# Decoder trunk on eight cores: ScalarE copies the differential accumulators out of PSUM, norm chain placed later, pooling parts and GpSimd pieces rearranged

## The chip, the cores and the metric

The kernel runs on the 8 cores of one Trainium2 chip. Each core computes one sequence of the batch of 8, with the same program and no exchange. The time is the device time of the slowest core in microseconds (us). Engine names: TensorE (PE), VectorE (DVE), ScalarE (ACT), GpSimd (POOL), SyncE (SP).

## What is computed

Two layers, each of which mixes tokens in three branches, then runs an expert mixer and a gated embedding. Cut to what the change touches:

```python
h = rms_norm(x, attn_norm_g[l]);  proj = h @ w_in[l]          # D = 1024, S = 2048
u_pool, dq, dk, dv, fq, fk, fv, fz, gz = split(proj)
y_pool = pool_mixer(u_pool)             # 4 groups of 128 channels, windows 2/4/8/16, minus identity, then a matrix
# differential attention, 4 heads: q, k RMS-normed over 64, rotary on 16 dims, causal softmax
a = softmax(q1 k1 / 8) - lam * softmax(q2 k2 / 8)
o_diff = rms_norm(a @ dv, diff_subln_g[l]) * (1 - lam_init)
# forgetting attention, 8 heads: q, k RMS-normed, logits + (F_t - F_s), F = cumsum(log sigmoid)
y_fox = softmax(fq fk / 8 + F_t - F_s) @ fv
x = x + (sum over branches of sigmoid(gate) * (y @ w_branch)) @ w_out[l]
x = x + moe(x);  x = x + sigmoid(rms_norm(x) @ W_g) * (p[l] @ W_p)
```

## The kernel before, in words

Each layer is a row of stages: norm and transpose of x, attention with pooling, branches and gates, output projection, experts, embedding. The change lies in the attention stage alone (`attention_pe`, `attention_act`, `attention_dve`, `attention_pool`).

**Units and steps.** Attention has 8 units, one after the other: units 0 to 3 are one differential head each (36 steps), units 4 to 7 two forgetting heads each (40 steps), 304 steps in all, numbered n. A differential unit has 8 query tiles T of 256 queries; tile T takes T+1 steps of 256 keys. It ends at step 0, 2, 5, 9, 14, 20, 27 and 35 of the unit. A forgetting unit has 4 tiles of 512 queries.

**The order is written out by hand.** All engines walk the same numbers n. In iteration n TensorE issues the scores of step n+1 (L806, L817), then jobs (below), then the value products of step n-1 (L864, L871). ScalarE takes the exponential of step n (L833, L835, L840, L842). The value products of a tile add up in PSUM banks 4 and 5, of which there is one set: the first value product of the next tile (`m == 0` in `value_pe`) waits for `o_free` of the tile before, which `out_dve` gives with its second L902. Two iterations after a tile's last step (`tile_end(n - 2)`) VectorE runs `out_dve`: reciprocal of the row sums (L889), times lambda (L893), first half scaled (L896), the second added (L902, twice), squares summed (L909, twice). L889, L896 and L902 read PSUM. GpSimd then makes the reciprocal root (L931, L933), and VectorE scales (L940).

**Jobs between scores and values.** While unit u runs, the q, k, v projections of unit u+1 are made in 32 parts of 4 matmuls (L674), spread over the unit. VectorE copies each pair of parts out (L688, L690 or L692, `raw_dve`). Four tiles make a group; its norm chain is: square on ScalarE (L699), sum on VectorE (L709), reciprocal root on ScalarE (L717, L719), scaling on VectorE (L726), gains and rotary on GpSimd (`gain_pool`, L744 to L750, or L736 in units 4 to 7), transposes on TensorE (job K, L783), copy on VectorE (L788). Pooling is 16 more pieces of work (g, q): projection (job U, L584), copy by ScalarE (L604), a halo copy, g+1 shifted sums and a difference on VectorE (L619, L629, L640), matrix (job W, L593), scaling by ScalarE (L599). Finished outputs are transposed too (job Y, L948, copied by L953). All jobs take PSUM banks 6 and 7 in turn, so a job waits until the last but one has been copied out. `decay_v_pool` on GpSimd multiplies the values of a forgetting unit with decays before their tile starts (L774, up to 2080 elements a row).

Of the kernel before, what the change touches and what calls it, by code (L numbers as in the profile page):

```python
# [58 lines left out]
def emit(nc, NL, layer0, table):  # L59
# [38 lines left out]
    with es:  # L98
# [22 lines left out]
        TBQ = [xb(20608 + 1024 * i, 1024) for i in range(2)]  # L121
        SQ = xb(22656, 1024)
# [125 lines left out]
        def qsl(q):  # L248
# [22 lines left out]
        s_mm, e_act, av_mm, o_rl, o_a, o_free, o_ss, o_eps, o_rs, y_dve, y_tp, y_copy = (  # L271
            sig(n) for n in ("s_mm", "e_act", "av_mm", "o_rl", "o_a", "o_free", "o_ss", "o_eps", "o_rs", "y_dve", "y_tp", "y_copy"))
# [20 lines left out]
        POOL_PARTS = [divmod(n, 4) for n in range(16)]  # L293

# [25 lines left out]
        def fill_parts():  # L320
            placed = spread(proj_parts(0), -LEAD, START[0] + EDGE)
            for u in range(7):
                parts = proj_parts(u + 1)
                if u >= 4:
                    for at, two in zip((26, 16, 6), reversed(pool_parts(3 * (u - 4), 3 * (u - 3)))):
                        parts[at:at] = two
                placed += spread(parts, START[u] + EDGE, START[u + 1] + EDGE)
            tail = [part for two in pool_parts(9, 16) for part in two]
            return placed + spread(tail, START[7] + EDGE, STEPS - 9)
# [7 lines left out]
        K_AT = {n + 9: v for n, v in GROUPS_AT.items() if v}  # L337
        W_AT = {n + 5: v for n, v in U_AT.items() if v}
        Y_AT = {START[u] + i: (u, g) for u in UNITS for i, g in (((8, 0), (15, 1), (26, 2)) if u < 4 else ((8, 0), (17, 1), (29, 2)))}
        Y_AT.update({START[u] + 5: (u - 1, 3) for u in UNITS if u})  # L340
# [387 lines left out]
        def gain_pool(e, li, u, g):  # L728
# [33 lines left out]
        def decay_v_pool(e, li, u, q):  # L762
            n = 4 * (u - 4) + q - 2
            if n >= 0:
                e.wait_ge(*av_mm.at(li, 4 + n // 4, FLAST[n % 4]))
            e.wait_ge(*p_raw.at(li, u, 4 * q + 3))
            if u == 4 and q == 0:
                e.wait_ge(*decay_act.at(li))
                e.wait_ge(*ones_pool.at(li, 3))
            if u == 5 and q == 0:  # L770
                e.wait_ge(*ones_pool.at(li, 4))
            for T in (2 * q, 2 * q + 1):
                n = 2 * T + 2
                ins = e.tensor_tensor(VP[T % 4][:, 0:n], Vf[u % 2][:, 0:n], decay[:, u - 4, 0:n, :, T].unsqueeze(3).to_broadcast([128, n, 2, 65]), ALU.mult)  # L774
            ins.then_inc(*vp_pool.up(li, u, q))
# [73 lines left out]
        def value_pe(e, li, u, i):  # L849
# [4 lines left out]
            if m == 0 and prev_tile(u, T):  # L854
                e.wait_ge(*o_free.at(li, *prev_tile(u, T)))
# [25 lines left out]

        def out_dve(e, li, u, T):
            if u < 4:
                O = PSa[:, 4:6, 0:258].rearrange("p j (a c) -> p j a c", a=2)
                rl = sm[:, 32:36].rearrange("p (j a) -> p j a", j=2)
                e.wait_ge(*av_mm.at(li, u, DLAST[T]))
                if prev_tile(u, T):
                    e.wait_ge(*o_free.at(li, *prev_tile(u, T)))
# [14 lines left out]
                ins.then_inc(*o_free.up(li, u, T))  # L903
                e.wait_ge(*o_free.at(li, u, T))
# [10 lines left out]
            e.wait_ge(*(o_free.at(li, pu, pT)))  # L915
# [62 lines left out]
        def attention_act(e, li):  # L978
            for n in SPAN:
# [15 lines left out]
                for g, q in U_AT.get(n - 1, []):  # L995
                    pool_u_act(e, li, g, q)

        def attention_dve(e, li):
            x_region_free(e, li)
            for n in SPAN:  # L1000
                if n == -LEAD:
                    forget_logit_dve(e, li)
                if tile_end(n - 2) is not None:
# [5 lines left out]
                for u, g in K_AT.get(n, []):  # L1009
                    qk_dve(e, li, u, g)  # L1010
                if n in Y_AT:
                    yT_dve(e, li, *Y_AT[n])
                for u, t in RAW_AT.get(n, []):
                    raw_dve(e, li, u, t)
# [17 lines left out]
        def attention_pool(e, li):  # L1032
# [19 lines left out]
            for n in SPAN:  # L1052
                u, i = FLAT[n] if n >= 0 else (-1, -1)
                if i == 1:
                    if u < 7:
                        weights_convert(e, li, u)
                    if u in (3, 4):
                        e.wait_ge(*av_mm.at(li, u - 1, nsteps(u - 1) - 1))
                        e.memset(Vf[(u + 1) % 2][:, :, :, 64:65], 1.0).then_inc(*ones_pool.up(li, u))
                if tile_end(n - 2) is not None and tile_end(n - 2)[0] < 4:  # L1060
                    subnorm_pool(e, li, *tile_end(n - 2))
# [8 lines left out]
                if i == 22 and u in (5, 6):  # L1070
                    pooling_load(e, li, u - 3)
# [755 lines left out]
```

## Time and profile before

| | us |
|---|---|
| median of 3 runs | 2995.09 |
| lowest, highest | 2994.24, 3193.27 |
| profiled execution, its own time | 3007.7 |
| span of its slowest core (core 0) | 3006.0 |
| shortest core span (core 3) | 2967.3 |

| engine, core 0 | busy us | share |
|---|---|---|
| TensorE matmul | 2484.1 | 83% |
| VectorE | 1553.6 | 52% |
| ScalarE | 1209.7 | 40% |
| GpSimd | 887.7 | 30% |

The profile is one execution on one core; "a <- b" after an idle time names what ended it. The differential units of the first layer run from 97.8 to 392.8 us, its forgetting units from there to about 669 us; those of the second layer from 1593.9 to 1888 and from there to about 2164 us. The times of the two layers' attention add up to about 1140 us of the 3006.

### The profile page before, as it was taken

To read this page: it belongs to the slowest core of one execution; us is meant where nothing else is said; L and a number is where in the kernel's file an instruction comes from. 1 tells how busy PE (TensorE), PEld (TensorE's weight loads), DVE (VectorE), ACT (ScalarE), POOL (GpSimd) and SP (SyncE) were. 2 spreads that over 40 slices of the span, in tenths; PEclk is the share of its full clock that TensorE was granted. 3 is DMA by queue.
4 is the path that set the end of the run, shared out by engine and by line. 5 is a ranking of instruction groups with operands and counts; after the bars stand their busy time and mean duration, and the time that the engine had idled before them with its cause. 6 is when DMAs were issued, how large, how long until landed. Compare 5 with 4: busy or idle time off the path is not lost.

```text
span 3006.0 us, 52290 instructions; the slowest of 8 cores (2967.3 to 3006.0 us)
## 1 busy us (share of the span) xinstructions
PE 2484.1 (83%) x17665; PEld 1310.3 (44%) x17857; DVE 1553.6 (52%) x2952; ACT 1209.7 (40%) x1705; POOL 887.7 (30%) x1037
## 2 busy tenths in 40 slices
PE   4788888868899579996667888887799995899967
PEld 3455545533344334443344555554344443444433
DVE  4666655563354723333756666555535455333356
ACT  5355556651112422122554555666521233222233
POOL 4333344431101222212433443444211112222141
PEclk9899999989999789998999999999899997999989
DMA  7444455724533276567353333344263433666473
GB/s 156 54 54 54 54 54 57 89 26 83 89 40 39 73 217 203 197 183 177 86 131 54 54 54 54 54 64 82 26 121 55 46 50 124 207 199 203 152 189 126
DMA packets 212351, 302.78 MB, mean 101 GB/s; under 512 B 154992, under 2 KB 163712, under 8 KB 203392
## 3 DMA queue, kind: packets, MB, share of 16 engines
q0 software_dynamic: 179008, 215.53, 39.7%
q1 hardware_dynamic: 33088, 83.90, 7.8%
q8 instruction: 153, 2.51, 0.3%
q14 instruction: 102, 0.84, 0.1%
HBM read 340.57 MB, written 104.96 MB: 148 GB/s over the span
## 4 chain that ended last, share of the span: by engine, by line
PE 63%; DVE 12%; issue 10%; DMA 7%; ACT 4%; POOL 4%; DVEq 0%; ACTq 0%; POOLq 0%; SPq 0%
PE PSa L1129 10%; PE PSa L674 9%; PE PSa L1450 6%; PE PSa L1472 6%; PE PSa L1455 6%; PE PSa L1134 5%; PE PSa L1552 3%; DMA wsl<-w_branch 3%; PE PSa L864 3%; PE PSa L817 2%; DVE PR L629 2%; PE PSa L806 2%; PE PSa L1145 2%; PE PSa L871 2%; PE PSa L584 1%
## 5 line engine op out<-in xcount | busy, mean ns | idle before, releaser
L674 PE MATMUL PSa<-wsl,hT 128*128 128x384 bf16 x2048 | 434.3, 345 | 65.8 <-DVE x_sb L788 25.9
L1129 PE MATMUL PSa<-hT,wsl 128*128 128x512 bf16 x1504 | 370.7, 387 | 32.7 <-DMA wsl<-w_branch 28.6
L1161 ACT ACTIVATE TB<-PSa 128x512 bf16<-128x512 f32 x192 | 114.6, 597 | 471.5 <-PE PSa L1129 467.5
L833 ACT ACTIVATE x_sb<-PSa 128x1024 bf16<-128x1024 f32 x224 | 221.8, 1020 | 111.8 <-PE PSa L806 111.7
L674 PEld LDWEIGHTS PSa<-wsl,hT 128*128 128x128 bf16 x2048 | 180.7, 101 | 184.5 <-issue 113.8
L840 ACT ACTIVATE x_sb<-PSa 128x1024 bf16<-128x1024 f32 x224 | 225.3, 1023 | 70.7 <-PE PSa L817 64.9
L1129 PEld LDWEIGHTS PSa<-hT,wsl 128*128 128x128 bf16 x1536 | 151.9, 99 | 220.4 <-issue 46.7
L864 PE MATMUL PSa<-x_sb 128*128 128x129 bf16 x2176 | 180.4, 227 | 68.7 <-DVE x_sb L902 68.7
L688 DVE COPY TFa<-PSa 128x256 f32<-128x256 f32 x256 | 107.7, 421 | 243.0 <-PE PSa L674 242.9
L1497 DVE TENSOR_TENSOR TFa<-TFa,PSa 128x512 f32<-128x512 f32 x112 | 77.0, 687 | 282.6 <-PE PSa L1455 282.6
L1472 PE MATMUL PSa<-R,yT 128*128 128x512 bf16 x868 | 195.8, 384 | 8.1 <-DVE yT L1500 3.8
L864 PEld LDWEIGHTS PSa<-x_sb 128*128 128x128 bf16 x2176 | 146.2, 101 | 119.8 <-issue 101.1
L1134 PE MATMUL PSa<-yT,wsl 128*128 128x512 bf16 x754 | 197.8, 383 | 0.7
L1182 DVE TENSOR_TENSOR TB<-TB,PSa 128x512 bf16<-128x512 bf16 x128 | 88.0, 687 | 173.5 <-PE PSa L1134 169.8
L1109 POOL DMA_DIRECT2D wsl<-w_in x48 | 42.5, 886 | 445.5 <-PE PSa L1134 427.0
L1552 PE MATMUL PSa<-wsl,hT 128*128 128x512 bf16 x491 | 121.2, 388 | 46.5 <-ACT hT L460 45.8
L774 POOL TENSOR_TENSOR R<-x_sb 128x260 bf16<-128x260 f32 (+3 forms) x64 | 141.2, 2226 | 30.6 <-PE PSa L871 30.4
L736 POOL TENSOR_TENSOR x_sb<-TFa,qkg 128x1024 bf16<-128x1024 f32 x32 | 75.3, 2352 | 252.7 <-DVE TFa L726 252.7
L1483 ACT COPY TFa<-PSa 128x512 f32<-128x512 f32 x56 | 32.8, 585 | 283.9 <-PE PSa L1445 167.3
L871 PE MATMUL PSa<-R,x_sb 128*128 128x65 bf16 x2176 | 124.0, 197 | 16.1 <-DVE x_sb L921 8.4
L1472 PEld LDWEIGHTS PSa<-R,yT 128*128 128x128 bf16 x896 | 87.6, 99 | 112.7 <-issue 12.6
L1486 ACT ACTIVATE TFa<-PSa 128x512 f32<-128x512 f32 x112 | 66.9, 597 | 173.6 <-PE PSa L1450 173.5
(262 smaller groups left out, 4545.2 us busy)
## 6 DMA issues: line engine op xcount, KB each, us to landing
wgu_s<-moe_w_gu POOLq DMA_DIRECT2D x16, 2048.0 KB, 17.1
wsl<-w_in POOLq DMA_DIRECT2D x96, 256.0 KB, 5.6
y_s<-PR SPq DMA_DIRECT2D x38, 512.0 KB, 4.4
x_sb<-x SPq DMA_DIRECT2D x8, 2048.0 KB, 13.4
wdn_s<-moe_w_dn POOLq DMA_DIRECT2D x16, 1024.0 KB, 23.5
y_s<-yT SPq DMA_DIRECT2D x18, 512.0 KB, 3.5
h_s<-yT SPq DMA_DIRECT2D x32, 256.0 KB, 2.5
x_s<-x_sb SPq DMA_DIRECT2D x4, 2048.0 KB, 7.4
```

The costliest lines, as they stand in the source:

```text
L674: ins = e.matmul(bk[:, 0:384], hT[:, k, tsl(t)], wv[:, k, 0:384], start=(k == 0), stop=(k == 7))
L774: ins = e.tensor_tensor(VP[T % 4][:, 0:n], Vf[u % 2][:, 0:n], decay[:, u - 4, 0:n, :, T].unsqueeze(3).to_broadcast([128, n, 2, 65]), ALU.mult)
L833: e.activation(P, PSa[:, b0:b0 + 2, :].rearrange("p b c -> p (b c)"), AF.Exp, scale=0.125).then_inc(*e_act.up(li, u, i))
L840: e.activation(P, PSa[:, b0:b0 + 2, :].rearrange("p b c -> p (b c)"), AF.Exp, scale=0.125).then_inc(*e_act.up(li, u, i))
L864: ins = e.matmul(pb[4 + j][:, a * 129:(a + 1) * 129], P[:, at:at + 128], Vd[u % 2][:, kb, :], start=(kb == 0 and a == 0), stop=(kb == 2 * ...
L871: ins = e.matmul(pb[4 + a][:, j * 65:(j + 1) * 65], P[:, at:at + 128], VP[(2 * T + j // 2) % 4][:, m, a, :], start=(m == 0 and j == 0), st ...
L1129: ins = e.matmul(pb[bg], wv[:, k, :], hT[:, k, qsl(q)], start=(k == 0), stop=(k == 7))
L1134: ins = e.matmul(pb[bb], wv[:, 8 + k, :], yT[:, n * 4 + k, qsl(q)], start=(k == 0), stop=(k == 3))
L1450: ins = e.matmul(pb[2 * fc], wv[:, k, fc * 128:(fc + 1) * 128], hTs[j % 2][:, k, :], start=(k == 0), stop=(k == 7))
L1455: ins = e.matmul(pb[2 * fc + 1], wv[:, k, 256 + fc * 128:256 + (fc + 1) * 128], hTs[j % 2][:, k, :], start=(k == 0), stop=(k == 7))
L1472: ins = e.matmul(pb[4 + ix % 3], ACT4[j % 2][:, c, tt * 128:(tt + 1) * 128], WD[c // 2][:, c % 2, cg * 512:(cg + 1) * 512], start=(c == 0) ...
L1552: ins = e.matmul(pb[ba], hT[:, k, tsl(t)], wv[:, k, :], start=(k == 0), stop=(k == 7))
```

## The change

It does six things. (1) ScalarE copies the two accumulator banks of a differential tile to an SBUF buffer of two slots (`OS`), two iterations after the tile's last step, behind the exponential of that iteration. The next tile's first value product waits for this copy (`o_out`), and `out_dve` reads the copy; it runs one iteration later, behind the raw copies. (2) The norm chain of a group comes later: square 3 instead of 1 iterations after the group's last copy, sum 4 instead of 3, root 6 instead of 4, scaling and gains 6 instead of 5, K job 11 instead of 9. (3) The Y jobs of differential units come 2 iterations later, sub-norm scaling 5 instead of 3 after a tile's end. (4) VectorE does its copies in the order of the jobs. (5) Pooling: 3, 3, 4 and 6 pieces in units 4 to 7 instead of 3, 3, 3 and 7, the last six at fixed steps; its VectorE part 3 instead of 2 iterations after its U job, its W job 6 instead of 5. (6) GpSimd's long operations are cut: the gain of forgetting units in two halves, the decayed values in pieces of four key tiles.

```diff
+        OS = [xf(14416 + 1032 * i, 516).rearrange("p (j a c) -> p j a c", j=2, a=2) for i in range(2)]
...
+        POOL_FROM = (0, 3, 6, 10)
+        POOL_TAIL = (272, 276, 281, 285, 289, 293)
+        POOL_AMONG = {4: (6, 16, 26), 5: (6, 16, 26), 6: (4, 12, 20, 28)}
...
-        K_AT = {n + 9: v for n, v in GROUPS_AT.items() if v}
-        W_AT = {n + 5: v for n, v in U_AT.items() if v}
+        K_AT = {n + 11: v for n, v in GROUPS_AT.items() if v}
+        W_AT = {n + 6: v for n, v in U_AT.items() if v}
...
-                e.tensor_tensor(out.rearrange("p (t c) -> p t c", t=4), raw.rearrange("p (t c) -> p t c", t=4), qkg[1][:].unsqueeze(1).to_broadcast([128, 4, 256]), ALU.mult).then_inc(*p_qk.up(li, u, g))
+                for t in range(0, 4, 2):
+                    ins = e.tensor_tensor(out.rearrange("p (t c) -> p t c", t=4)[:, t:t + 2], raw.rearrange("p (t c) -> p t c", t=4)[:, t:t + 2], qkg[1][:].unsqueeze(1).to_broadcast([128, 2, 256]), ALU.mult)
+                ins.then_inc(*p_qk.up(li, u, g))
...
-                ins = e.tensor_tensor(VP[T % 4][:, 0:n], Vf[u % 2][:, 0:n], decay[:, u - 4, 0:n, :, T].unsqueeze(3).to_broadcast([128, n, 2, 65]), ALU.mult)
+                for a in range(0, n, 4):
+                    b = min(n, a + 4)
+                    ins = e.tensor_tensor(VP[T % 4][:, a:b], Vf[u % 2][:, a:b], decay[:, u - 4, a:b, :, T].unsqueeze(3).to_broadcast([128, b - a, 2, 65]), ALU.mult)
...
             if m == 0 and prev_tile(u, T):
-                e.wait_ge(*o_free.at(li, *prev_tile(u, T)))
+                e.wait_ge(*(o_out if prev_tile(u, T)[0] < 4 else o_free).at(li, *prev_tile(u, T)))
...
+        def out_act(e, li, u, T):
+            e.wait_ge(*av_mm.at(li, u, DLAST[T]))
+            n = 8 * u + T - 2
+            if n >= 0:
+                e.wait_ge(*o_dd.at(li, n // 8, n % 8))
+            e.copy(OS[T % 2].rearrange("p j a c -> p j (a c)"), PSa[:, 4:6, 0:258]).then_inc(*o_out.up(li, u, T))
...
-                O = PSa[:, 4:6, 0:258].rearrange("p j (a c) -> p j a c", a=2)
+                O = OS[T % 2]
...
-                e.wait_ge(*av_mm.at(li, u, DLAST[T]))
+                e.wait_ge(*o_out.at(li, u, T))
                 if prev_tile(u, T):
-                    e.wait_ge(*o_free.at(li, *prev_tile(u, T)))
+                    e.wait_ge(*o_dd.at(li, *prev_tile(u, T)))
...
-                for u, g in groups_at(n - 1):
+                if tile_end(n - 2) is not None and tile_end(n - 2)[0] < 4:
+                    out_act(e, li, *tile_end(n - 2))
+                for u, g in groups_at(n - 3):
                     square_act(e, li, u, g)
...
-                if tile_end(n - 2) is not None:
+                if tile_end(n - 2) is not None and tile_end(n - 2)[0] >= 4:
                     out_dve(e, li, *tile_end(n - 2))
...
-                for u, g in groups_at(n - 3):
+                if tile_end(n - 3) is not None and tile_end(n - 3)[0] < 4:
+                    out_dve(e, li, *tile_end(n - 3))
+                for u, g in groups_at(n - 4):
                     sum_dve(e, li, u, g)
-                for u, g in groups_at(n - 5):
+                for u, g in groups_at(n - 6):
                     norm_qk_dve(e, li, u, g)
...
-                for v, g in groups_at(n - 5):
+                for v, g in groups_at(n - 6):
                     gain_pool(e, li, v, g)
```

The first steps of unit 1 on ScalarE, before. `PSa` is PSUM, `x_sb` the region that holds the attention's buffers; L833 and L835 are exponentials, L699 the square of a group; the names behind "waits" are semaphores, `av_mm` that of the value products.

```order
L835 ACTIVATE x_sb<-PSa 128x2x384 [waits s_mm,av_mm] x2
L717 ACTIVATE sm<-sm,eps_t 128x16 [waits p_qn,p_sum]
L719 ACTIVATE sm<-sm 128x16 [waits p_rs]
L833 ACTIVATE x_sb<-PSa 128x1024 [waits s_mm,av_mm]
L835 ACTIVATE x_sb<-PSa 128x2x384 [waits s_mm,av_mm]
L833 ACTIVATE x_sb<-PSa 128x1024 [waits s_mm,av_mm] x2
L835 ACTIVATE x_sb<-PSa 128x2x384 [waits s_mm,av_mm]
```

The same steps in the changed kernel, whose lines are numbered a little higher.

```order
L845 ACTIVATE x_sb<-PSa 128x2x384 [waits s_mm,av_mm]
L843 ACTIVATE x_sb<-PSa 128x1024 [waits s_mm,av_mm]
L897 COPY x_sb<-PSa 128x516 [waits av_mm,o_dd]
L845 ACTIVATE x_sb<-PSa 128x2x384 [waits s_mm,av_mm]
L897 COPY x_sb<-PSa 128x516 [waits av_mm,o_dd]
L723 ACTIVATE sm<-sm,eps_t 128x16 [waits p_qn,p_sum]
L725 ACTIVATE sm<-sm 128x16 [waits p_rs]
L843 ACTIVATE x_sb<-PSa 128x1024 [waits s_mm,av_mm] x2
L897 COPY x_sb<-PSa 128x516 [waits av_mm,o_dd]
L845 ACTIVATE x_sb<-PSa 128x2x384 [waits s_mm,av_mm]
```

Behind the exponentials of steps 1, 2 and 4 of the unit now stands a copy of 516 elements, which waits for the value products of a tile's last step.

GpSimd at the start of unit 6, before: the end of unit 5 (L774 of 260 and 520 elements, two gains L736), the weight conversions of unit 6, and then its decayed values.

```order
L774 TENSOR_TENSOR R<-x_sb 128x260
L774 TENSOR_TENSOR R<-x_sb 128x520
L736 TENSOR_TENSOR x_sb<-TFa,qkg 128x1024 x2
L657 DMA wgu_s<-moe_w_gu 64x16384
L658 DMA wdn_s<-moe_w_dn 32x16384
L774 TENSOR_TENSOR R<-x_sb 128x780
L774 TENSOR_TENSOR R<-x_sb 128x1040
```

The same place in the changed kernel.

```order
L784 TENSOR_TENSOR R<-x_sb 128x520
L743 TENSOR_TENSOR x_sb<-TFa,qkg 128x512 x2
L663 DMA wgu_s<-moe_w_gu 64x16384
L664 DMA wdn_s<-moe_w_dn 32x16384
L784 TENSOR_TENSOR R<-x_sb 128x520
L784 TENSOR_TENSOR R<-x_sb 128x260
L784 TENSOR_TENSOR R<-x_sb 128x520 x2
L743 TENSOR_TENSOR x_sb<-TFa,qkg 128x512 x2
```

The second of the two gains has moved from ahead of the conversions and the values of 780 and 1040 elements to behind them, and these are four pieces now.

## Rows read from the trace of the kernel before

**Rows 1.** Span and mean granted clock of each core and die.

```profile
core 0: 3006.0 us, clock 0.942
core 3: 2967.3 us, clock 0.948
die 0 (median of its cores): 2986.5 us, clock 0.943
die 1 (median of its cores): 2979.3 us, clock 0.944
```

**Rows 2.** TensorE's waits, differential units of layer 1: us in total, times, longest.

```profile
PE PSa L864 <- DVE x_sb L902: 35.4, 24, 3.8
PE PSa L806 <- ACT x_sb L833: 6.2, 10, 1.0
PE PSa L674 <- DVE x_sb L692: 3.7, 3, 2.1
```

**Rows 3.** The same, differential units of layer 2 (1593.9 to 1888 us).

```profile
PE PSa L864 <- DVE x_sb L902: 33.3, 24, 4.0
```

**Rows 4.** Timeline around the third tile of unit 1: start, duration, instruction, idle before.

```profile
183.59 0.61 DVE L940 SCALAR_TENSOR_TENSOR x_sb<-x_sb,sm,subg 128x128 bf16<-128x128 f32 x2 [0.92 <-POOL sm L933]
185.13 0.61 DVE L902 SCALAR_TENSOR_TENSOR x_sb<-PSa,sm,x_sb 128x128 f32<-128x128 f32 x2 [0.17 <-DVE x_sb L896]
185.89 0.62 PE L864 MATMUL PSa<-x_sb 128*128 128x129 bf16 x8 [3.29 <-DVE x_sb L902]
...
191.30 1.48 PE L674 MATMUL PSa<-wsl,hT 128*128 128x384 bf16 x8
```

**Rows 5.** Stretches: length, busy us of PE, PEld, DVE, ACT, POOL, PEclk, DMA, GB/s.

```profile
171.10:241.50 70.40, 58.96 (x625) 37.13 (x624) 45.93 (x136) 39.27 (x48) 28.31 (x41) 0.98 0.55 65
118.90:187.10 68.20, 55.58 (x600) 34.65 (x598) 47.35 (x141) 37.37 (x46) 27.70 (x41) 1.00 0.47 49
187.10:190.50 3.40, 3.40 (x26) 2.14 (x23) 1.54 (x4) 2.97 (x3) 0.62 (x1) 0.50 0.42 48
255.40:262.20 6.80, 5.65 (x41) 3.78 (x42) 3.42 (x13) 2.99 (x3) 0.92 (x2) 0.50 0.69 77
630.90:637.70 6.80, 2.76 (x15) 1.30 (x15) 5.47 (x8) 3.00 (x4) 6.06 (x7) 0.50 0.68 12
```

**Rows 6.** Groups of ScalarE by shape: count, busy us, mean ns, idle before.

```profile
L833 ACT ACTIVATE x_sb<-PSa 128x1024 bf16<-128x1024 f32 x224 | 221.8, 1020 | 111.8 <-PE PSa L806 111.7
L604 ACT COPY PR<-PSa 128x512 f32<-128x512 f32 x32 | 18.7, 584 | 34.6 <-DVE PR L619 34.6
```

**Rows 7.** TensorE's waits, forgetting units of layer 1 (392.8 to 671 us).

```profile
PE PSa L674 <- DVE x_sb L788: 12.9, 3, 4.7
PE PSa L593 <- ACT PR L604: 9.3, 3, 8.2
PE PSa L674 <- DVE x_sb L692: 8.3, 8, 1.9
PE PSa L871 <- DVE x_sb L902: 2.3, 1, 2.3
```

**Rows 8.** The same, forgetting units of layer 2 (1888 to 2167 us).

```profile
PE PSa L674 <- DVE x_sb L788: 13.0, 3, 4.7
PE PSa L593 <- ACT PR L604: 9.5, 3, 8.2
```

**Rows 9.** Timeline in unit 7 of layer 1, VectorE and GpSimd.

```profile
622.63 9.84 DVE L629 TENSOR_TENSOR PR<-PR 128x527 f32<-128x527 f32 x3
...
624.05 7.86 POOL L774 TENSOR_TENSOR R<-x_sb 128x1820 bf16<-128x1820 f32 x2
```

**Rows 10.** Groups of GpSimd by shape.

```profile
L736 POOL TENSOR_TENSOR x_sb<-TFa,qkg 128x1024 bf16<-128x1024 f32 x32 | 75.3, 2352 | 252.7 <-DVE TFa L726 252.7
L774 POOL TENSOR_TENSOR R<-x_sb 128x1040 bf16<-128x1040 f32 x8 | 16.6, 2069 | 0.0
L774 POOL TENSOR_TENSOR R<-x_sb 128x520 bf16<-128x520 f32 x8 | 8.6, 1074 | 0.0
```

**Rows 11.** One line of VectorE each: durations in ns, minimum/median/maximum.

```profile
L909 DVE SCALAR_TENSOR_TENSOR x_sb<-x_sb x128: 284/292/1901, 103.2 to 1893.3; 128x128 f32<-128x128 f32 x128
L629 DVE TENSOR_TENSOR PR<-PR x80: 696/707/4358, 421.7 to 2156.7; 128x527 f32<-128x527 f32 x32, 128x526 f32<-128x526 f32 x24, 128x524 f32<-128x524 f32 x16, 128x520 f32<-128x520 f32 x8
```

**Rows 12.** Groups of VectorE by shape, differential units of layer 1.

```profile
L909 DVE SCALAR_TENSOR_TENSOR x_sb<-x_sb 128x128 f32<-128x128 f32 x62 | 25.8, 452 | 5.6 <-DVE x_sb L902 5.2
L896 DVE TENSOR_TENSOR x_sb<-PSa,sm 128x256 f32<-128x256 f32 x31 | 12.9, 416 | 0.2 <-issue 0.2
L902 DVE SCALAR_TENSOR_TENSOR x_sb<-PSa,sm,x_sb 128x128 f32<-128x128 f32 x62 | 18.9, 346 | 5.2 <-DVE x_sb L896 5.0
```

More of the change, by code:

```diff
@@ L270, in emit @@
         pwl_load = [sig("pwl_load%d" % i) for i in range(2)]
[L271 to L272 removed]
+        s_mm, e_act, av_mm, o_rl, o_a, o_out, o_free, o_dd, o_ss, o_eps, o_rs, y_dve, y_tp, y_copy = (
+            sig(n) for n in ("s_mm", "e_act", "av_mm", "o_rl", "o_a", "o_out", "o_free", "o_dd", "o_ss", "o_eps", "o_rs", "y_dve", "y_tp", "y_copy"))
         x_spill, x_back = [sig("x_spill%d" % i) for i in range(4)], [sig("x_back%d" % i) for i in range(4)]
@@ L324, in fill_parts @@
                 if u >= 4:
-                    for at, two in zip((26, 16, 6), reversed(pool_parts(3 * (u - 4), 3 * (u - 3)))):
+                    two_of = pool_parts(POOL_FROM[u - 4], POOL_FROM[u - 3])
+                    for at, two in zip(reversed(POOL_AMONG[u]), reversed(two_of)):
                         parts[at:at] = two
                 placed += spread(parts, START[u] + EDGE, START[u + 1] + EDGE)
-            tail = [part for two in pool_parts(9, 16) for part in two]
-            return placed + spread(tail, START[7] + EDGE, STEPS - 9)
+            for at, two in zip(POOL_TAIL, pool_parts(10, 16)):
+                placed += [(at, two[0]), (at + 1, two[1])]
+            return placed
         PARTS = {}
@@ L994, in attention_act @@
                     pool_w_act(e, li, g, q)
-                for g, q in U_AT.get(n - 1, []):
+                for g, q in U_AT.get(n - 2, []):
                     pool_u_act(e, li, g, q)
@@ L1008, in attention_dve @@
                     lambda_dve(e, li)
[L1009 to L1014, printed above, removed]
-                for u, g in groups_at(n - 3):
+                for job in step_jobs(n):
+                    if job[0] == "K":
+                        qk_dve(e, li, *job[1:])
+                    elif job[0] == "Y":
+                        yT_dve(e, li, *job[1:])
+                    elif job[0] == "P" and job[3]:
+                        raw_dve(e, li, *job[1:3])
+                if tile_end(n - 3) is not None and tile_end(n - 3)[0] < 4:
+                    out_dve(e, li, *tile_end(n - 3))
+                for u, g in groups_at(n - 4):
                     sum_dve(e, li, u, g)
-                for u, g in groups_at(n - 5):
+                for u, g in groups_at(n - 6):
                     norm_qk_dve(e, li, u, g)
@@ L1024, in attention_dve @@
                     pool_halo_dve(e, li, g, q)
-                for g, q in U_AT.get(n - 2, []):
+                for g, q in U_AT.get(n - 3, []):
                     pool_u_dve(e, li, g, q)
-                if tile_end(n - 3) is not None and tile_end(n - 3)[0] < 4:
-                    subnorm_dve(e, li, *tile_end(n - 3))
+                if tile_end(n - 5) is not None and tile_end(n - 5)[0] < 4:
+                    subnorm_dve(e, li, *tile_end(n - 5))
             out_dve(e, li, 7, 3)
@@ L1056, in attention_pool @@
                         weights_convert(e, li, u)
[L1057 to L1061, printed above, removed]
+                if (u, i) in ((3, 1), (4, 5)):
+                    e.wait_ge(*av_mm.at(li, u - 1, nsteps(u - 1) - 1))
+                    if u == 4:
+                        e.wait_ge(*o_dd.at(li, 3, 7))
+                    e.memset(Vf[(u + 1) % 2][:, :, :, 64:65], 1.0).then_inc(*ones_pool.up(li, u))
+                if tile_end(n - 3) is not None and tile_end(n - 3)[0] < 4:
+                    subnorm_pool(e, li, *tile_end(n - 3))
                 if u >= 4 and i == 1:
@@ L1069, in attention_pool @@
                     decay_v_pool(e, li, u, 3)
-                if i == 22 and u in (5, 6):
-                    pooling_load(e, li, u - 3)
+                if (u, i) in ((5, 20), (7, 2)):
+                    pooling_load(e, li, 2 if u == 5 else 3)
                 if u == 6 and i == 20:
                     weights_convert(e, li, 7)
-                for v, g in groups_at(n - 5):
+                for v, g in groups_at(n - 6):
                     gain_pool(e, li, v, g)
```

12 lines of the change are left out of this document (6 added, 6 removed).

## The prediction

> **What bounds the kernel now.** I read the cores first: core 0 is the slowest with 3006.0 us, the two dies agree within 8 us and their clocks are alike [rows 1]. So I read core 0. Its profiled execution took 3007.7 us, 1.7 us more than the span and 12.6 us more than the median of the runs, 2995.1. The sum below is made against 3007.7 and moved down by 12.6 at the end.
>
> The changed stage is the attention. One differential unit, unit 1 of layer 1, takes 70.4 us, in which TensorE is busy for 59.0, VectorE for 45.9, ScalarE for 39.3 and GpSimd for 28.3 [rows 5]. No engine but TensorE is near full. So the question is what TensorE waits for. The waits answer it in one row per layer: the first value product of a new tile waits for VectorE's last read of the old tile's accumulators, 35.4 us in layer 1 and 33.3 us in layer 2, 24 times each [rows 2, 3]. What TensorE waits for ScalarE is 6.2 us. The timeline of the longest kind shows the mechanism [rows 4]: VectorE is late, since it stands in order behind a scaling that waits for GpSimd (0.92 us idle), reaches its last read at 185.13, and TensorE has stood still for 3.29 us when it goes on at 185.89. One more such wait, at the first forgetting tile, costs 2.3 us a layer [rows 7].
>
> The stall has a second price. In the stretch after it, from 187.10 to 190.50, the granted clock is 0.50 (1.2 GHz), against 1.00 (2.4 GHz) in the 68 us before; after the same stall of unit 2 it is 0.50 for 6.80 us [rows 5]. Each layer's differential units have about 27 us of such stretches behind these stalls (8 of 3.4 us in each layer, as read along the units).
>
> In the forgetting units two other waits lead: three times, at the start of units 5, 6 and 7, a projection waits for a K copy, 12.9 and 13.0 us; and a W job waits up to 8.2 us in unit 7, 9.3 and 9.5 us a layer [rows 7, 8]. Both have VectorE's pooling sums behind them. Three of them, 0.71 us each at the median, take 9.84 us while GpSimd works for 7.86 us on decayed values [rows 9, 11].
>
> **The change, part by part.**
>
> (a) *The copy replaces the reads.* TensorE no longer waits for seven VectorE operations and what stands before them, but for one ScalarE copy of 516 elements. The nearest row is a copy of 512 out of PSUM, 0.584 us [rows 6], so 0.59. It starts when the tile's last value product ends. TensorE has the scores of the next step and, by the placement, one or two projection parts to issue before it needs the banks; two parts took 1.48 us, so one takes about 0.74 [rows 4]. That covers 0.59 plus a semaphore's hop of some 0.15 us (between the end of L902 at 185.74 and 185.89). I take the wait as gone: 35.4 + 33.3 + 2 x 2.3 = **-73.3**. Bounds: nothing gone, 0; all gone, -73.3.
>
> (b) *ScalarE pays for it.* 64 copies x 0.59 = 37.8 us, 4.7 a unit, so 44 of some 62 us. The exponential of the next step stands behind the copy, but its scores are only issued after the same value product, so it loses about 0.4 us, and TensorE needs it two steps later. It shows where TensorE already waits for exponentials, 6.2 us a layer in 10 waits. Taking 0.6 us more at 10 waits a layer gives **+12**. Bounds: 0 and +37.8.
>
> (c) *The clock.* 2 x 27 us at half clock do the work of half that time at full clock, so at most -27 comes back; ScalarE is busy 2.97 of the 3.40 us of one such stretch [rows 5], so it would not have let TensorE run twice as fast. I take 60%: **-16**.
>
> (d) *The later chain in differential units.* K and Y jobs 2 iterations later cost TensorE nothing; the first K of a unit is needed only at the next unit's start. 0.
>
> (e) *GpSimd's pieces.* L774 of 520 elements takes 1.074 us and of 1040 takes 2.069 [rows 10], so cutting costs next to nothing: the 96 more operations at 2 x 1.074 - 2.069 = 0.08 us are 8 us of GpSimd, hidden, since it is 40% busy. What it buys: a pooling sum that meets GpSimd waits at most about 1.07 us and not up to 3.6 (4.358 - 0.707) [rows 11]. Three sums in unit 7 then take about 3 x (0.71 + 1.07) = 5.3 us instead of 9.84 [rows 9]. The 8.2 us wait shrinks by these 4.5 us and by the slack that the fixed places give; I take -6.5 a layer, **-13**. The three waits at the unit starts, 12.9 us, lose the same way, some 2.5 us each, and about 1.3 each since sums, W and K jobs stand later in the unit and less is crowded at its start. Against it stands the gain that moved behind the decayed values on GpSimd: four pieces of 3 x 1.07 + 0.6 = 3.8 us now come before a gain of 2.35 [rows 10], and the K job one or two steps later may wait about 1 us each time. Together 3 x (2.5 + 1.3 - 1) = 8.5 a layer, **-17**. Bounds of (e): 0 and -44.7 (12.9 + 13.0 + 9.3 + 9.5).
>
> (f) *The clock behind those.* The stretch at half clock around the 8.2 us stall is 6.80 us, with TensorE busy for 2.76 of it [rows 5]; a few of 3.4 us follow the others. I take **-8** of a possible -18.
>
> (g) *VectorE's new exposure.* A VectorE operation whose operands all lie in SBUF is seen held by GpSimd: L909 has a median of 0.292 and a maximum of 1.901 us [rows 11], and 62 of them in layer 1 average 0.452, so 0.16 over the median each [rows 12]. L896 and L902, which read PSUM, are never held (0.416 and 0.346 on average) [rows 12]. Now they read the copy. 96 such operations a layer x 0.16 = 15 us more of VectorE a layer, 4 a unit: from 46 of 70 to 50 of some 62. In order behind them stand raw copies, which give the banks of the jobs free; these waits were 3.7 us a layer in differential units and 8.3 in the others [rows 2, 7]. I take them to grow by half to double the first and add what tighter steps bring: **+25** over both layers, the least certain term. Bounds: 0 and +31 for the holds themselves.
> The Trainium skill, "SBUF — State Buffer", section "Who interferes with whom", says that a VectorE instruction with two SBUF inputs contends with a GpSimd instruction that reads SBUF; by that rule the exposure in (g) is real and speaks against this change, and the trace agrees: L909 is held and L902, with one SBUF tensor, is not. Without that rule (g) would be 0 and the sum -115.
>
> Sum: -73.3 + 12 - 16 - 13 - 17 - 8 + 25 = -90. 3007.7 - 90 = 2918, less 12.6 is **2905 us**, 3.0% below the median.
>
> **Rivals.**
>
> *The stall only moves (2955 us).* TensorE no longer waits for the banks, but VectorE remains as late as it was, and the projection that follows waits for its raw copy, or the K job for GpSimd. For it: VectorE is held more than before, as in (g), and small waits of this kind stand at many steps already [rows 2, 7]. Against it: VectorE has 24 us free of 70 and the raw copies now stand ahead of `out_dve`. If half of (a) and half of (c), (e) and (f) come back: -(73.3 + 16 + 30 + 8) / 2 + 12 + 12 = -40, so 2955.
>
> *ScalarE becomes the path (slower, 3056 us).* The copy waits for the value product with every later exponential behind it. If the pair of wait and copy is not hidden, each tile end costs ScalarE the time from the end of an exponential to the end of the value product, up to one pass of scores, projections and values of some 1.7 us, and 0.59 of copy: 64 x 2.3 = 147 us, less 73.3 and the 38 of (e) and (f), plus the 25 of (g): +61, so 2995 + 61 = 3056. It decides once ScalarE's free time per unit, 31 us of 70 [rows 5], is used up by 8 such ends of 2.3 (18 us) and the exponentials still come late. The free time speaks against it.
>
> *More than the sum (2860 us).* All of (a) and (e) go, the clock stays up, and VectorE's holds stay off the path: -73.3 + 4 - 22 - 38 - 12 + 6 = -135.
>
> *The change does nothing there.* The accumulators' wait is a plain row on the critical engine, so I give this nothing of its own.
>
> **How the numbers follow.** Forecast around 2905 (from 2880 to 2935): 0.60. Stall moves, 2935 to 2985: 0.25. More than the sum, below 2880: 0.09. ScalarE the path, above 2985: 0.06, half of it above 3055. The range from 2865 to 2960 leaves out about 0.2: a third of the moved stall, the slow case and the tail of the best one. A measurement of this kernel tells about 2%, 60 us, from no change. Below 2935 lie 0.60 + 0.09 = 0.69; within 2% of 2995 lie 0.28; above 3055 lies 0.03.
>
> **What would show it.** Right: no wait of the value products for VectorE in differential units; a ScalarE copy of about 0.59 us, 64 times; differential units of 62 to 64 us; fewer stretches at half clock; VectorE's operations on the copy with maxima well above their medians; the 8.2 us wait in unit 7 below 3 us; the unit starts 5, 6, 7 with waits of 1 to 2 us. Wrong: value products that wait for L897, exponentials later than the scores by more than a copy, projections that wait for raw copies for over 20 us a layer, or a K job that waits for GpSimd at the unit starts. The other stages should keep their times.

## The result

The changed kernel takes **2952.64 us** (median of 4, 2948.97 to 2954.46) against 2999.11 for the kernel before in the same comparison; the ratio is 0.985, with a 95% interval from 0.9825 to 0.987. That is 46 us, about half of the 90 forecast: clear of noise, but below the 2% (60 us) that the prediction named as telling from no change. The time lies where the first rival put it (2955). Its profiled execution took 2953.8 us. Executions in which the cores of a die got a lower clock are left out of the times and ratios below (of e1, e10, e11 and e14 two executions remain, and both times are given; of e13's profile the waits are those of the other die).

Stage times, read from the first and last exponential of each stage, median of the 8 cores of one execution each, us:

| kernel | diff. units, layer 1 | forg. units, 1 | diff., 2 | forg., 2 | median time or ratio |
|---|---|---|---|---|---|
| before | 294.3 | 273.1 | 292.8 | 274.3 | 2995.1 |
| changed | 273.0 | 280.3 | 271.9 | 278.9 | 0.985 |
| e1 copy alone | 271.6 | 278.8 | 268.9 | 280.4 | 2955.0, 2955.2 |
| e5 pieces alone | 292.4 | 262.6 | 289.9 | 263.2 | 0.992 |
| e6 copy and pieces | 270.8 | 267.2 | 269.1 | 267.7 | 0.981 |
| e9 e6, last sub-norm later | 270.4 | 265.4 | 268.9 | 264.6 | **0.975** |
| e12 e6, new pooling places | 268.4 | 279.2 | 268.8 | 277.6 | 0.983 |
| e3 norm chain early | 270.1 | 279.5 | 268.8 | 279.0 | 0.987 |
| e4 old pooling | 273.7 | 279.9 | 272.0 | 283.2 | 0.986 |
| e7 gain first | 273.0 | 276.7 | 272.2 | 276.4 | 0.985 |
| e2 whole pieces | 274.4 | 304.3 | 273.0 | 304.4 | 1.004 |

The differential units gain 42 us in both layers, the forgetting units **lose** 12. The rest came before and between them: the first exponential starts at 94.9 instead of 98.6 us, the lead-in of layer 2 takes 31.5 instead of 35.7 us, and about 8 us lie in the stages between, which the change does not touch (see the end of "Why the prediction missed").

TensorE's waits in the changed kernel, differential units of layer 1 (it answers to [rows 2]: us in total, times, longest):

```profile
PE PSa L680 <- DVE x_sb L696: 6.5, 4, 2.1
PE PSa L966 <- DVE x_sb L696: 6.3, 3, 2.8
PE PSa L793 <- DVE x_sb L696: 5.5, 2, 2.9
PE PSa L680 <- DVE Gc L566: 3.9, 1, 3.9
PE PSa L966 <- DVE x_sb L698: 2.8, 1, 2.8
...
PE PSa L816 <- ACT x_sb L845: 1.2, 1, 1.2
...
PE PSa L874 <- ACT x_sb L897: 0.6, 2, 0.3
```

The 35.4 us wait of the value products is gone; for the copy they wait 0.6 us. In its place, projections (L680), K jobs (L793) and Y jobs (L966) wait for VectorE's raw copies (L694, L696, L698): 21.1 us in these rows and 0.9 in a smaller one, where the kernel before had 5.2 (3.7 in [rows 2] and 1.5 behind L690).

The same view, forgetting units of layer 1 (to [rows 7]):

```profile
PE PSa L881 <- DVE x_sb L939: 24.8, 8, 9.8
PE PSa L599 <- DVE x_sb L698: 4.6, 3, 3.0
PE PSa L680 <- ACT PR L610: 3.6, 2, 1.8
PE PSa L680 <- DVE x_sb L698: 3.5, 4, 2.1
PE PSa L680 <- DVE x_sb L798: 2.4, 1, 2.4
```

The waits of 12.9 and 9.3 us are down, but there is one that had not been there: 24.8 us, the first value product of a forgetting tile waiting for VectorE's last read (L939) of the tile before. Its three longest are 6.2 us at step 6 of unit 4, and 9.8 and 5.2 us at steps 6 and 14 of unit 7. The timeline of the changed kernel shows the 9.8 (start, duration, instruction, idle before):

```profile
584.02 2.96 POOL L743 TENSOR_TENSOR x_sb<-TFa,qkg 128x512 bf16<-128x512 f32 x2
...
584.53 6.10 DVE L635 TENSOR_TENSOR PR<-PR 128x527 f32<-128x527 f32 x3
...
587.92 6.25 POOL L784 TENSOR_TENSOR R<-x_sb 128x520 bf16<-128x520 f32 x6
590.80 3.92 DVE L646 SCALAR_TENSOR_TENSOR PR<-PR 128x512 bf16<-128x512 f32 x1 [0.17 <-DVE PR L635]
594.64 0.20 DVE L935 RECIPROCAL sm<-PSa 128x8 f32<-128x8 f32 x1
595.01 0.76 DVE L939 TENSOR_TENSOR x_sb<-PSa,sm 128x256 bf16<-128x256 f32 x2 [0.17 <-DVE sm L935]
...
596.02 0.60 PE L881 MATMUL PSa<-R,x_sb 128*128 128x65 bf16 x8 [9.79 <-DVE x_sb L939]
```

VectorE makes the pooling sums of unit 6's last piece (L635, L646) ahead of `out_dve`. They meet GpSimd's gain and then the decayed values of the third tile (L784). These wait in both kernels for the value products of the unit's first tile. In the kernel before they still had to wait for them at this place, and started behind VectorE's sums:

```profile
609.05 5.17 POOL L774 TENSOR_TENSOR R<-x_sb 128x1300 bf16<-128x1300 f32 x2 [4.81 <-PE PSa L871]
```

Here they start without a wait, and fall on the sums. Three L635 of 0.71 us at the median and one L646 of 0.69 at its shortest take 10.2 us. TensorE stands through 9.8 of them.

The clock, which the prediction had counted as coming back, did not. Stretches of the same view as [rows 5], the changed kernel's differential units of layer 1 and then its forgetting units:

```profile
95.90:368.90 273.00, 238.78 (x2482) 151.04 (x2480) 194.20 (x548) 177.13 (x225) 117.78 (x162) 0.94 0.54 59
368.90:651.80 282.90, 232.28 (x2269) 135.16 (x2270) 159.97 (x302) 174.52 (x233) 135.36 (x128) 0.92 0.46 54
```

The kernel before:

```profile
98.80:392.80 294.00, 243.94 (x2499) 152.71 (x2498) 189.07 (x552) 159.32 (x195) 109.83 (x155) 0.95 0.46 52
392.80:667.20 274.40, 220.12 (x2230) 131.08 (x2252) 163.12 (x297) 174.43 (x231) 119.84 (x70) 0.95 0.55 58
```

### The profile page after: what moved, and what is told of

It reads as the page before. It is cut to its first block, busy times and chain, and to the rows that moved or that the text cites. A ratio compares the mean times of both kernels' runs of the same rounds, so it can differ in the third digit from the quotient of the medians.

```text
span 2952.1 us, 52798 instructions; the slowest of 8 cores (2924.8 to 2952.1 us)
## 1 busy us (share of the span) xinstructions
PE 2498.9 (85%) x17857; PEld 1312.1 (44%) x17857; DVE 1556.5 (53%) x2952; ACT 1243.5 (42%) x1769; POOL 936.1 (32%) x1165
## 4 chain that ended last, share of the span: by engine, by line
PE 67%; DVE 12%; issue 8%; DMA 6%; ACT 3%; POOL 2%; DVEq 0%; ACTq 0%; POOLq 0%; SPq 0%
PE PSa L680 11%; PE PSa L1154 10%; PE PSa L1497 7%; PE PSa L1475 7%; PE PSa L1480 6%; PE PSa L1159 5%; PE PSa L874 3%; PE PSa L1577 3%; DMA wsl<-w_branch 3%; PE PSa L827 2%; PE PSa L816 2%; PE PSa L1170 2%; PE PSa L881 2%; DVE PR L635 2%; PE PSa L590 1%
## 5 line engine op out<-in xcount | busy, mean ns | idle before, releaser
L680 PE MATMUL PSa<-wsl,hT 128*128 128x384 bf16 x2048 | 435.8, 345 | 45.1 <-DVE x_sb L696 13.0
L680 PEld LDWEIGHTS PSa<-wsl,hT 128*128 128x128 bf16 x2048 | 180.0, 102 | 198.8 <-issue 129.7
L694 DVE COPY TFa<-PSa 128x256 f32<-128x256 f32 x256 | 107.9, 422 | 249.9 <-PE PSa L680 249.6
L784 POOL TENSOR_TENSOR R<-x_sb 128x520 bf16<-128x520 f32 (+1 forms) x160 | 169.3, 1089 | 55.6 <-PE PSa L881 55.5
L881 PEld LDWEIGHTS PSa<-R,x_sb 128*128 128x128 bf16 x2176 | 111.5, 102 | 106.3 <-issue 75.0
L743 POOL TENSOR_TENSOR x_sb<-TFa,qkg 128x512 bf16<-128x512 f32 x64 | 86.3, 1368 | 195.8 <-DVE TFa L732 195.8
## 6 DMA issues: line engine op xcount, KB each, us to landing
x_sb<-x SPq DMA_DIRECT2D x8, 2048.0 KB, 10.6
```

The source lines that it names most:

```text
L680: ins = e.matmul(bk[:, 0:384], hT[:, k, tsl(t)], wv[:, k, 0:384], start=(k == 0), stop=(k == 7))
L784: ins = e.tensor_tensor(VP[T % 4][:, a:b], Vf[u % 2][:, a:b], decay[:, u - 4, a:b, :, T].unsqueeze(3).to_broadcast([128, b - a, 2, 65]), A ...
L881: ins = e.matmul(pb[4 + a][:, j * 65:(j + 1) * 65], P[:, at:at + 128], VP[(2 * T + j // 2) % 4][:, m, a, :], start=(m == 0 and j == 0), st ...
```

## The experiments

The theory after the result (A): copy and pieces are both gains, and the two moves, of the norm chain and of the pooling, take part of them back in the forgetting units. Rival (B): pieces are worth nothing, since a held VectorE operation waits through several.

**e1, the copy alone**: the changed kernel with parts 2, 5 and 6 undone, so that parts 1, 3 and 4 are left.

```diff
-        K_AT = {n + 11: v for n, v in GROUPS_AT.items() if v}
-        W_AT = {n + 6: v for n, v in U_AT.items() if v}
+        K_AT = {n + 9: v for n, v in GROUPS_AT.items() if v}
+        W_AT = {n + 5: v for n, v in U_AT.items() if v}
...
```

> Kernel before plus the ScalarE copy of the differential accumulators with the places that go with it (VectorE's out_dve behind the raw copies, sub-norm and Y jobs later); norm chain, pooling and GpSimd pieces as before. Theory A (the copy gives all the gain there is, in the differential units; the other parts take some back in the forgetting units): differential units 273 us a layer as in the changed kernel, forgetting units 275 as before, so about -42: 2955 us or a little less. Rival B (the later norm chain is needed for the gain): differential units at 280 or more a layer with projections or K jobs that wait for GpSimd, 2970 or more.

2955 us, as much as the whole change. The differential units are even 1.4 and 3.0 us faster than the changed kernel's; the forgetting units are 6 slower than before. The waits of e1, differential and then forgetting units of layer 1, core 0:

```profile
PE PSa L678 <- DVE x_sb L694: 7.7, 12, 0.9
PE PSa L868 <- ACT x_sb L891: 7.5, 7, 1.4
PE PSa L787 <- POOL x_sb L754: 6.9, 6, 1.9
...
PE PSa L875 <- DVE x_sb L933: 14.9, 6, 10.6
```

Here the value products wait 7.5 us for the copy (L891) and K jobs 6.9 us for GpSimd, none longer than 1.9. The clock did come back in the differential units (0.97). The 10.6 us wait is at step 6 of unit 4. It comes with the copy and its places, not with the later chain.

```profile
96.70:368.00 271.30, 235.24 (x2491) 149.33 (x2490) 183.93 (x552) 175.49 (x225) 115.87 (x155) 0.97 0.53 57
```

**e2, whole operations on GpSimd** in the changed kernel (part 6 undone).

> Changed kernel with GpSimd's gains and decayed values in whole operations again. Theory A (a VectorE operation that is held does not get in between two pieces reliably, it waited 3.92 us through three pieces in the changed kernel's trace): within 8 us of the changed kernel, 2945 to 2960. Rival B (the prediction's: each piece lets VectorE in, holds shrink from up to 3.6 to about 1.07 us): without the pieces 20 to 30 us slower, 2975 or more.

Theory A here was wrong as written, and the prediction's own step right in sign: without the pieces the change is no gain at all (1.004, 1.001 to 1.006), forgetting units 304 us a layer instead of 280. Some 50 us over both layers is about twice what rival B had.

**e5, the pieces alone** on the kernel before.

> Kernel before with only GpSimd's pieces made smaller. Theory A (pieces do not let VectorE in reliably): forgetting units within 3 us of 275 a layer, 2990 to 3000 us. Rival B (they do): the waits of 12.9 and 9.3 us a layer halve, forgetting units 264 a layer, about 2973 us.

0.992 (0.989 to 0.995), forgetting units 10.5 and 11.1 us less. What W jobs wait for in layer 1, a raw copy or the copy of a U job (L593 as in [rows 7]):

```profile
PE PSa L593 <- DVE x_sb L692: 15.7, 6, 4.0
PE PSa L593 <- ACT PR L604: 5.1, 3, 3.3
```

The 8.2 us wait of unit 7 is 3.3. Those at the starts of units 6 and 7 are still 4.0 and 3.9.

**e4, old pooling** in the changed kernel (part 5 undone).

> Changed kernel with the pooling as before: 3, 3, 3 and 7 pieces, VectorE's part 2 and the W job 5 iterations after the U job, the last seven spread. Theory A (the 9.8 us wait of a value product in unit 7 comes from the pooling sums that the change put ahead of out_dve there, while GpSimd works): forgetting units 282 to about 275 us a layer, 2940. Rival B (the new pooling places saved the 8.2 us wait in unit 7 and the 9.8 us have another source): forgetting units 285 or more a layer, 2960 or more.

Neither: 0.986, forgetting units no faster. Without the new places unit 7 takes 71.4 instead of 74.3, but unit 6 takes 71.8 instead of 68.0.

**e6, copy and pieces**, with old norm chain and pooling.

> The ScalarE copy with its places and GpSimd's pieces; norm chain and pooling as before. Theory A (copy and pieces are the two gains, about -45 and -24 us alone; the later norm chain and the new pooling together give about 20 of it back): the two add up, -69, 2930 us, forgetting units about 268 us a layer. Rival B (copy and pieces overlap, the norm chain and pooling of the change are neutral or needed): 2945 to 2955 us, like the changed kernel.

Theory A: 0.981 (0.978 to 0.983). The gains add up within 4 us: attention of both layers 1134.7 us before (median of the cores' sums), less 35.3 (e1) and less 28.0 (e5) would be 1071.4; it is 1075.2.

**e3, norm chain early** in the changed kernel (part 2 undone).

> Changed kernel with only the norm chain at its old places (square 1, sum 3, root 4, scaling and gains 5, K job 9 iterations after a group's last copy). Theory A (the later chain is what takes the gain back, by the 9.8 and 5.2 us waits of value products in unit 7, when GpSimd's gain comes behind the decayed values and VectorE is held): forgetting units from 280 to about 268 us a layer, differential units 270 to 273, 2930 us. Rival B (the new pooling places do it, and the later chain helps by keeping K jobs from waiting for GpSimd): 2950 or more.

Rival B in part: 0.987, forgetting units still 279, and a wait of 9.4 us at step 6 of unit 7 remains. Together with e4: in the forgetting units each of the two moves alone takes back what both together do. In the differential units the early chain is 3 us a layer faster, and here the clock does come back. Differential units of layers 1 and 2 in e3, then those of layer 2 in the changed kernel, core 0 of each:

```profile
97.90:371.00 273.10, 237.21 (x2496) 150.18 (x2496) 183.79 (x552) 175.22 (x227) 116.72 (x157) 0.97 0.52 57
1565.50:1834.40 268.90, 232.84 (x2498) 148.12 (x2497) 184.80 (x552) 174.96 (x228) 117.19 (x157) 0.99 0.37 56
1556.70:1828.60 271.90, 239.01 (x2482) 151.36 (x2480) 193.49 (x548) 177.07 (x225) 117.82 (x162) 0.93 0.38 60
```

The clock has two levels, so a mean of 0.93 over 271.9 us is about 38 us at 1.2 GHz, and 0.99 over 268.9 about 5. It is the later norm chain that kept it down.

**e12, only the pooling's places** added to e6.

> Copy and pieces with the pooling of the change only in its places (3, 3, 4 and 6, last six at fixed steps), its VectorE part and W job as early as before. Attention of e6: 1075 us in both layers; with all of the new pooling 1098. If the places cost (theory P1): 1090 or more, 2955 us. If it is the later VectorE part and W job (theory P2): 1072 to 1080, 2940 us.

P1: attention from 1075 to 1094 us, 12 and 10 us in the forgetting units. Its value products wait in unit 7 as those of the changed kernel do (layer 1, core 0; the 9.5 is at step 6):

```profile
PE PSa L881 <- DVE x_sb L939: 29.0, 9, 9.5
```

**e13, the fourth piece of unit 6 earlier** in the changed kernel.

```diff
-        POOL_AMONG = {4: (6, 16, 26), 5: (6, 16, 26), 6: (4, 12, 20, 28)}
+        POOL_AMONG = {4: (6, 16, 26), 5: (6, 16, 26), 6: (4, 10, 17, 24)}
```

> Changed kernel with the four pooling pieces of unit 6 at parts 4, 10, 17 and 24 instead of 4, 12, 20 and 28. Theory P1a (the 9.8 us wait at step 6 of unit 7 comes from the last piece of unit 6, whose three sums VectorE makes ahead of out_dve of unit 7's first tile while GpSimd works): that wait below 4 us, unit 7 at 69 instead of 74 us, forgetting units 5 to 8 us less a layer, 2940. Rival P1b (the sums come into VectorE's way wherever they stand, as units hold more pieces): within 3 us a layer.

The 9.8 us wait is gone and unit 7 takes 68.0 instead of 74.3. But unit 6 takes 73.8 instead of 68.0: W jobs wait 4.0 us at step 35 of unit 6 and 4.7 at step 5 of unit 7. The place makes the wait, and moving it moves the wait: rival P1b (1 to 2 us less a layer in the stage, and the whole at 0.990 no faster than the changed kernel).

**e7, the gain first on GpSimd**.

```diff
+                for v, g in groups_at(n - 6):
+                    gain_pool(e, li, v, g)
                 if u >= 4 and i == 1:
                     decay_v_pool(e, li, u, 1)
```

> Changed kernel with GpSimd's gain of an iteration issued ahead of the decayed values of the same iteration. If the order on GpSimd alone causes the loss (theory A1): forgetting units down by 8 us a layer or more, 2937 or less. If it is VectorE's place in the chain, with its pooling sums ahead of out_dve (theory A2): within 5 us of the changed kernel, 2947 to 2957.

Forgetting units 3.6 and 2.5 us less, unit 7 from 74 to 69, unit 5 from 65 to 67; the time is the same (0.985), as A2 had it. The waits say more than the time: the 9.8 us at step 6 of unit 7 fall to 4.3, so GpSimd's order makes about half of that wait. But the wait of 6.2 us in unit 4 grows to 8.7, and in units 5 and 6 value products now wait 4.2 and 4.6 us for the decayed values themselves, which stand behind the gain:

```profile
PE PSa L881 <- DVE x_sb L939: 20.6, 6, 8.7
PE PSa L881 <- POOL R L784: 10.2, 4, 4.6
```

**e8, the wide gain of differential units in four pieces**, and **e15, the same gain on one of four token tiles**, which leaves the unrotated values of the other three zero.

> Changed kernel with GpSimd's gain of 768 elements in the differential units (1.85 us) in four pieces of 192. If VectorE's operations on the SBUF copy, held by GpSimd, are what keeps the differential units at 273 us a layer (PE then waits for raw copies at steps 7, 8 and 20): 3 to 6 us less a layer, 2940 to 2947. If it is only VectorE's order and its own work: within 3 us a layer, 2947 to 2957.

> Changed kernel in which GpSimd's gain of differential units multiplies only one of four token tiles in its widest operation (the 48 unrotated values a head of the other three stay zero), which takes about 1.3 us from each of 32 such operations. Prices term (g): if VectorE's waiting for GpSimd is what brings the 2.9 and 2.8 us waits of TensorE at steps 7 and 8, differential units fall by 8 us a layer or more, 2935 or less; if VectorE's own work and order do, by less than 4 us a layer, 2945 to 2952.

e8: 0.987, differential units 272.9 and 271.5, no gain. e15: 0.980; differential units 4.2 and 5.6 us less a layer, between its two readings, and 3.5 us less before the first exponential. The 2.9 us wait for the K job at step 7 shrinks to 1.7, the 2.8 us one behind it grows to 3.2. So GpSimd's time in this operation makes about 5 us a layer, against 22 us of waits for raw copies in layer 1; by the terms of the expectation the rest is VectorE's own work and order, which no run prices by itself.

**e9, the last differential sub-norm later**, on e6; **e14** the same on the changed kernel.

```diff
+                late = 7 if n == START[4] + 6 else 5
+                if tile_end(n - late) is not None and tile_end(n - late)[0] < 4 and (tile_end(n - late) != (3, 7) or late == 7):
+                    subnorm_dve(e, li, *tile_end(n - late))
```

> Copy and pieces, and the sub-norm scaling of the last differential tile placed behind the first forgetting tile's out_dve (step 6 instead of 4 of unit 4, its Y job at step 11). Theory: the one new wait of the copy kernels, 7.45 us at step 6 of unit 4 (a value product waits for VectorE, which waits for GpSimd in that scaling), goes: unit 4 from 69 to 64 us, about -10 over both layers, 2930. Rival: VectorE is late there for other reasons (held by the decayed values' pieces), and the wait stays above 5 us: 2940.

> Changed kernel with the last differential tile's sub-norm scaling behind the first forgetting tile's out_dve, as in e9. If the wait of 6.2 us at step 6 of unit 4 is that scaling's wait for GpSimd: 4 to 6 us less a layer, 2942. If the later norm chain is what makes VectorE late there: within 2 us a layer.

e9: **2922.3 us, 0.975 (0.971 to 0.978)**, faster than both kernels. Unit 4 takes 66.3 and 65.4 us instead of 69.1 and 68.5; the wait is 4.4 instead of 7.45 us, so the scaling made 3 of it; the theory had it gone. In time e9 and e6 differ by 0.6%, some 18 us, of which attention makes 6: the rest lies where the edit does nothing. e14: 2949.9 and 2955.5; the 6.2 us wait is 2.7, unit 4 takes 70.6 and 67.8 instead of 73.7 and 73.4, but the forgetting units as a whole only 1.0 and 4.6 less, as unit 6 grows.

**e10, pooling at parts 4, 14, 24**, and **e11, the later chain for the lead-in alone**, both on e9.

> The kernel of e9 with the pooling pieces of units 4 to 6 at parts 4, 14 and 24 instead of 6, 16 and 26. Theory (what the forgetting units lose is VectorE's pooling sums that fall on a unit's start, where GpSimd makes a gain and the first decayed values): the waits of 4.5 and 4.4 us at step 5 of units 6 and 7 shrink, 5 to 10 us less than e9. Rival (the sums only meet other work of GpSimd): within 3 us of e9.

> The kernel of e9 with the later norm chain for the groups of the lead-in alone (before step -6). Theory (the later chain is worth 4 us a layer in the lead-in, 35.7 to 31.5 us there, and costs only in the forgetting units): lead-in of layer 2 at 32 to 33 us, units as in e9, 6 us less than e9. Rival: the lead-in gained by something else, same as e9.

e10: the rival, or worse, 2922.7 and 2936.0, forgetting units 268.1 and 269.2. e11: lead-in of layer 2 33.0 instead of 34.4 us and first exponential at 94.2 instead of 96.3, but the differential units take 1 to 2 us more; 2920.8 and 2920.9, not to be told from e9.

## Why the prediction missed

Two steps made the miss. (e) counted the new pooling places among its gains of -30, and they cost 22 us in the forgetting units. (d) put the later norm chain at 0, and it costs 6 us in the differential units, in which it takes back the clock that (c) had counted on. Step by step:

- **(a) the copy replaces the reads, -73.3**: the wait on the differential banks went, as forecast, and 0.59 us for the copy was right (587 ns, 64 times):

```profile
L897 ACT COPY x_sb<-PSa 128x516 f32<-128x516 f32 x64 | 37.6, 587 | 15.6 <-PE PSa L874 8.9 <-DVE x_sb L919 5.9 <-issue 0.2
```

  Its last part failed: the 2 x 2.3 us at the first forgetting tile were booked as gone, and the wait there grew to 6.2 (10.6 in e1). I asked which wait the copy removes and not which it leaves: a forgetting tile still waits for VectorE, and VectorE, by part 3 of the change, now made the last sub-norm scaling just ahead of it. That scaling makes 3.0 us of the wait in e6 and 3.5 in the changed kernel (e9, e14); what makes the rest is open. The "seven VectorE operations" were a misreading too: the banks came free with the fifth, the second L902.
- **(b) ScalarE, +12**: wrong in sign for the changed kernel. TensorE waits 1.2 us for exponentials and 0.6 for the copy in layer 1's differential units, where it had waited 6.2 [rows 2]. In e1 it waits 2.9 and 7.5 us, 4 more than before, so about +8 over both layers.
- **(c), (f) the clock, -24**: failed. The granted clock's mean is 0.94 in the differential units, 0.95 before, and 0.92 in the forgetting units, 0.95 before. With the early chain (e1, e3) it is 0.97 in layer 1's differential units and 0.99 in e3's of layer 2: of the 27 us at half clock a layer, about 16 and 5 are left, so even without the later chain some are left, where (c) counted all as gone. With the later chain, TensorE's longest waits for raw copies, at the units' starts, are 2.6 to 3.2 us, where e1's longest is 1.6, and the clock is down again.
- **(d) the later chain, 0**: failed by the place that I left out. I looked at when K and Y are needed, not at what else VectorE and GpSimd then do. In the differential units it costs 3 us a layer (e3 against the changed kernel). In the forgetting units it costs 12.7 and 15.5 with the old pooling (e4 against e6) and nothing beside the new one. It gains 2 to 3 us a layer in the lead-in, which I had at zero too (first exponential at 94.9 and not at 97.0 as in e3).
- **(e) GpSimd's pieces and pooling, -30**: this is the largest part of the miss. The pieces alone gave -21.6 in the stage, but I booked the "slack that the fixed places give" as a gain, and the places cost 22 in the same stage (e12 against e6).
- **(g) VectorE's exposure, +25**: the sign is right, the cause only in its smaller part. Waits for VectorE, GpSimd and ScalarE in the banks of jobs grew from about 7 to 27 us in layer 1's differential units, so about +20 a layer, not +12.5. But GpSimd's time makes about 5 of it (e15), and VectorE is busy for only 5 us more (194.2 against 189.1 in the stretches above), not 15. L919, which reads the copy, is held: its mean is 542 ns, where L902, which read PSUM, had 346 [rows 12] and was never held. L913, a third of the 96 operations counted in (g), reads the copy too and is not held once in 64. The Trainium skill's "SBUF — State Buffer", section "Who interferes with whom" (two SBUF inputs contend with a GpSimd instruction that reads SBUF), agrees with L919's row; L913's shows that not every operation so exposed pays:

```profile
L902 DVE SCALAR_TENSOR_TENSOR x_sb<-PSa,sm,x_sb x128: 340/349/353, 102.5 to 1892.6; 128x128 f32<-128x128 f32 x128
L919 DVE SCALAR_TENSOR_TENSOR x_sb<-x_sb,sm x128: 339/352/1648, 104.7 to 1838.9; 128x128 f32<-128x128 f32 x128
L919 DVE SCALAR_TENSOR_TENSOR x_sb<-x_sb,sm 128x128 f32<-128x128 f32 x62 | 31.0, 542 | 5.6 <-DVE x_sb L913 5.4
L913 DVE TENSOR_TENSOR x_sb<-x_sb,sm x64: 410/418/427, 104.2 to 1837.2; 128x256 f32<-128x256 f32 x64
```

Against the sum: differential units were to give -24 us a layer and gave -21; forgetting units were to give -21 and gave +6. The rival "the stall only moves" had the right size, and half the right place: it named the raw copies, which took part of (a), but not the value products of unit 7. That its figure came out within 3 us is in part luck: it halves (e) because the stall moves, and (e) was lost by the pooling's places. "ScalarE becomes the path" is refuted by (b).

Left open is why each of the two moves alone costs as much in the forgetting units as both together. The units of layer 1 show where it lies (medians of the cores, against e6): the new pooling alone (e3) adds 0, 2, 7 and 4 us to units 4 to 7, the later chain alone (e4) about 3 to each, and both (the changed kernel) 5, 3, 0 and 6. So the pooling's cost in unit 6 goes when the chain is late, and no run shows the reason. Parts 1, 3 and 4 of the change were always run together, so what the order of VectorE's copies gives beside ScalarE's copy is not shown.

The 8 us between the layers are more likely a difference from one execution to the next than an effect of the change: from the last exponential of layer 1 to the start of layer 2's lead-in, the profiles have 871 us before and 863 changed, but 872 in e1 and e6 and 866 to 868 in all others, and none of these kernels touches the stages there.

## What to carry to other kernels

Where engines run a hand-written order, a move that is free by its due date still puts work next to other work: list what each in-order engine does in the iterations that it lands in, above all at a unit's start. When a wait on a shared buffer is removed, look at the next tile kind that still has it. And time the parts of a compound change apart: two of these gave -35 and -28 us in the stage, two others gave 23 to 34 back, each alone or both, and the sum of the first two with one more move beats the whole.

## What the runs showed of the hardware

A VectorE operation held by GpSimd does not always get in after one GpSimd instruction. In the timeline above L646, 0.69 us at its shortest, runs from 590.80 to 594.72, from the end of one piece through the next three of 1.05 us each, and ends 0.55 us behind the last of them:

```profile
L646 DVE SCALAR_TENSOR_TENSOR PR<-PR x24: 691/858/3922, 432.0 to 2105.9; 128x512 bf16<-128x512 f32 x24
```

So "at most one piece" in step (e) was wrong as a bound (1.07 us forecast, 3.92 at the most), although the shifted sums were held for less: the longest (L629, then L635) takes 2.98 us instead of 4.36, and 6.0 with whole operations in e2. GpSimd pays as well: its pieces of 520 elements take 1.181 us on average where whole operations of that size took 1.074 [rows 10]. Of the 128 pieces, 26 take 1.5 us or more, all of them beside a VectorE operation with two SBUF inputs:

```profile
L784 POOL TENSOR_TENSOR R<-x_sb 128x520 bf16<-128x520 f32 x128 | 148.4, 1181 | 49.6 <-PE PSa L881 49.5
```
